# Weight slabs ahead of the gate results in the load queue at three unit changes of a feed-forward stage

## The edit

At the unit before each change of the K group (units 21, 25 and 29 of each layer), the two weight loads of the next unit are issued before the gate loads for `P_11` and `P_T1` instead of after them. All other units keep their order.

```diff
                     for n in range(N_UNITS):
                         g = STARTS.index(n + 1) if n + 1 in STARTS else 0
-                        if g:
-                            for q in (P_11, P_T1):
-                                for p in (A, B):
-                                    load_gates(g, q, p)
                         if n < LAST:
                             load_raw(n + 1, 0)
                             load_raw(n + 1, 1)
                         else:
                             load_slabs(sp, min(FIRST_LOAD[l + 1] + RR, len(LOADS)))
+                        if g:
+                            for q in (P_11, P_T1):
+                                for p in (A, B):
+                                    load_gates(g, q, p)
                         if 1 <= n <= FT:
                             store_gate(n - 1)
                         if g:
                             for q in (P_21, P_22):
                                 for p in (A, B):
                                     load_gates(g, q, p)
```

## What the kernel has to compute

```python
def conv_ffn(h, w_up_l, conv_w_l, conv_b_l, w_down_l, buf):
    u = h @ w_up_l                                  # 1024 -> 5632
    up = jnp.concatenate([buf.astype(u.dtype), u], axis=1)
    c = conv_b_l
    for j in range(CONV_W):                         # causal depthwise conv, width 3
        c = c + up[:, j:j + L] * conv_w_l[j]
    a, b = jnp.split(c, 2, axis=-1)
    y = (jax.nn.silu(a) * b) @ w_down_l             # 2816 -> 1024
```

## Where the time went without the edit

| | |
|---|---|
| time, median of 3 | 3350.73 us (3349.15 to 3352.57) |
| profiled execution | time 3351.13 us, span 3349.3 us |
| busy share PE / DVE / ACT / POOL | 91% / 67% / 45% / 35% |
| `gates` to `hl_f`, 24 loads of 516 KB | 5.6 us median from issue to landing |
| `w_raw` from the weight stream, 284 loads of 512 KB | 3.6 us median from issue to landing |
| `gates` from `f_c`, 44 stores of 516 KB | 2.8 us median from issue to landing |
| granted TensorE clock, 2985 to 2996 us, ahead of a change | 1.00 of full speed |
| granted TensorE clock, 2996 to 3054 us, across it | 0.80 of full speed |

### One profiled run, no edit

The page is one execution under the profiler, slowest core; times in us unless marked ns, Lnnn a source line. Parts: engine busy times, 40 slices in busy tenths (PEclk is TensorE's granted clock), DMA queues, the critical chain, the costliest instruction groups (busy, mean ns, idle before and its releaser), DMA issues. The chain is left out here.

```text
span 3349.3 us, 57862 instructions
## 1 busy us (share of the span) xinstructions
PE 3053.3 (91%) x23292; PEld 2903.8 (87%) x23292; DVE 2233.6 (67%) x3027; ACT 1498.5 (45%) x2616; POOL 1177.3 (35%) x664
## 2 busy tenths in 40 slices
PE   8999999999699999768889999999986999997677
PEld 8999789987599999768789997899876999997676
DVE  7887755443687777665587877563446877776665
ACT  6442554343455555433345426553434555554322
POOL 1111330111555555544411113301135555545443
PEclk9999999999799999889999999999998999998888
DMA  5112342216222223222321122421162222231223
GB/s 183 46 52 61 95 170 77 69 51 226 98 77 77 78 86 100 73 84 83 109 85 46 54 77 84 165 83 57 51 233 91 87 85 77 77 127 45 82 77 123
DMA packets 123304, 309.67 MB, mean 92 GB/s; under 512 B 9888, under 2 KB 69536, under 8 KB 119456
## 3 DMA queue, kind: packets, MB, share of 16 engines
q1 hardware_dynamic: 122752, 305.91, 27.4%
q10 hardware_dynamic: 288, 0.06, 0.0%
HBM read 245.91 MB, written 54.75 MB: 90 GB/s over the span
## 5 line engine op out<-in xcount | busy, mean ns | idle before, releaser
L325 PE MATMUL ps<-hh,w_hi 128*128 128x258 f32 (+3 forms) x4320 | 1352.0, 313 | 199.7 <-issue 73.2
L326 PE MATMUL ps<-hl,w_hi 128*128 128x258 f32 (+3 forms) x4320 | 1322.0, 306 | 0.0
L327 PE MATMUL ps<-hh,w_lo 128*128 128x258 f32 (+3 forms) x4320 | 1320.8, 306 | 0.0
L325 PEld LDWEIGHTS ps<-hh,w_hi 128*128 128x128 f32 x4320 | 835.3, 193 | 227.0 <-issue 167.7
L326 PEld LDWEIGHTS ps<-hl,w_hi 128*128 128x128 f32 x4320 | 837.4, 194 | 3.1 <-issue 0.5
L327 PEld LDWEIGHTS ps<-hh,w_lo 128*128 128x128 f32 x4320 | 834.7, 193 | 0.0
L310 POOL TENSOR_TENSOR w_lo<-w_raw,w_hi 128x1024 fp32r<-128x1024 f32 x134 | 349.8, 2614 | 1365.0 <-ACT w_hi L302 1365.0
L2262 POOL TENSOR_TENSOR w_lo<-w_lo_f,w_hi 128x512 fp32r<-128x512 f32 (+1 forms) x272 | 380.1, 1410 | 403.6 <-DVE w_lo_f L2921 301.9
L2262 POOL TENSOR_TENSOR w_lo<-w_raw,w_hi 128x512 fp32r<-128x512 f32 (+1 forms) x204 | 319.4, 1567 | 339.3 <-ACT w_hi L2625 336.2
L2625 ACT ACTIVATE w_hi<-w_lo_f 128x512 fp32r<-128x512 f32 (+1 forms) x272 | 167.8, 617 | 431.0 <-DVE w_lo_f L2921 430.8
L325 PE MATMUL ps<-Y_r,w_hi 128*128 128x258 f32 x1056 | 301.1, 285 | 16.4 <-ACT xT L2648 14.1
(11 more groups left out here) (381 smaller groups left out, 5085.4 us busy)
## 6 DMA issues: line engine op xcount, KB each, us to landing
w_raw<-in_w_stream SPq DMA_DIRECT2D x284, 512.0 KB, 3.6
gates<-f_c SPq DMA_DIRECT2D x44, 516.0 KB, 2.8
hl_f<-gates SPq DMA_DIRECT2D x24, 516.0 KB, 5.6
out_y_cols<-xT SPq DMA_DIRECT2D x6, 1376.0 KB, 8.4
xT<-out_y_cols SPq DMA_DIRECT2D x2, 4128.0 KB, 13.6
Y<-out_y_cols SPq DMA_DIRECT2D x12, 688.0 KB, 6.5
mem_keys<-in_cache_mem_k SPq DMA_DIRECT2D x6, 1024.0 KB, 5.3
Y<-in_cache_mem_k SPq DMA_DIRECT2D x6, 1024.0 KB, 8.0
```

Of the source, the lines that this page charges most:

```text
L325: nc.tensor.matmul(out, whi, mhi, start=start, stop=False, skip_group_check=reopened)
L326: nc.tensor.matmul(out, whi, mlo, start=False, stop=False, skip_group_check=reopened)
L327: return nc.tensor.matmul(out, wlo, mhi, start=False, stop=stop, skip_group_check=reopened)
```

## On the chip

About level: a run takes 0.23% more time than it did.

| | before | after |
|---|---|---|
| time, median of 20 | 3350.59 us (3345.75 to 3355.47) | 3358.94 us (3355.99 to 3363.39) |
| ratio to before, with its 95% interval | | 1.0023 (1.0016 to 1.003) |
| span of the profiled execution | 3349.3 us | 3357.6 us |

The account below looks back on a forecast made before the run. The prediction took VectorE to set the time at each layer's three changes, where TensorE runs dry. +8 us at the first change and -5 at the other two gave +3, 3354 us, range 3345 to 3363.

Parts of the forecast that it names:

- The route of the loss: First change of each layer: late loads for P_11 push silu, gate product and its store back by about 5 us.
- Its size: First change: about 5 us later, part absorbed as slabs no longer hold VectorE; +4 us per layer, +8 in all.
- The gain at the second and third change: Second and third change: first block combination falls into VectorE's slab wait; 1.4 and 1.2 us gained, -5 us over two layers.
- the estimate of the landing: Second and third change: gates for P_T1, now last of the six, land about where the slabs landed before.
- The sum: Whole kernel: +8 and -5 us give +3 us, 3354 us, no change within 0.2%.
- the band of 0.2% that was called likeliest: Whole kernel: time the same within 0.2%, chance 0.56, against 0.12 for faster and 0.32 for slower.
- The way to a slower end: Nothing of the first change's 5 us absorbed, later gates eat the other two changes' gains: 3361 us; slower had chance 0.32.

## Review

### Why the prediction held in its mechanism and missed in one term

**The main cause.** At the first change of each layer, the gate loads for P_11, the operand that the next unit's first product reads, stand behind two weight-slab issues that wait for their buffers, though the tiles that they fill were free. They go out 5.15 us later than before, counted from the same GpSimd operation at the start of the unit (+4.27 against -0.88 us in layer 1). The new order at that change alone cost 6.95 us (3358.44 against 3351.49); letting only the loads for P_11 out first, with all else as changed, gave 3349.48 us, no loss. The Trainium skill's page "DMA: Bandwidth & Descriptors", in "Anatomy of one DMA — SWDGE (gpsimd) path", says of DMA engines in general that a DMA's wait on a semaphore is spent on the issuing sequencer, before dispatch. The trace agrees for these loads, which SP issues: in layer 1 the gate issues start 0.11 us after the last slab issue ends.

**The route of the loss: right.** The prediction said that late loads for P_11 would push back ScalarE's silu, which stands behind the copies of them, VectorE's gate product and the product's store, behind which the loads for P_21 and P_22 stand, by about 5 us. In the profile of layer 1 the product and the store moved back 5.66 us and the loads for P_22 5.47; in layer 0 the product moved 7.4 us. With the silu put ahead of the copies of P_11 the changed kernel took 3355.84 us, 3.10 us less, while the same edit on the kernel before gave nothing (3351.04 against 3351.70). The rest of the loss, about 4 us, stayed: with the silu ahead, VectorE still began the combination that needs P_22 2.7 us later than before.

**Its size: right, in part by luck.** Of the 5 us, 4 were to remain per layer, 8 in all, because VectorE would no longer wait for slabs after the product. The first change alone cost 6.95 us; its stretch grew by 3.64 and 3.52 us in the two layers. In layer 1 of the whole change's profile the slab wait of 2.56 us after the product did vanish, and the combinations of P_T1 came only 3.55 us later. But a wait of 1.69 us for the gates of P_22 took that back: the combinations that need them came 5.28 us later. What was absorbed in the end came from a place that the prediction did not name: the four combinations from there on took 5.51 us instead of 6.82, and the subtractions behind them began 3.96 us later than before.

**The gain at the second and third change: the step that failed.** The prediction took 1.4 and 1.2 us per layer, 5 in all, because VectorE's first combination of slab blocks would fall into the old slab wait while the gates for P_T1 land "about where the slabs landed". (That combination took 1.19 and 1.01 us; for the 0.2 us above it no reason was given.) The slabs did land earlier, 5.2 us in layer 1's second change, and the block combination did fall into the wait. But the gates landed later than the slabs had. The new order at these two changes alone measured 3352.16 against 3351.49 us, so no gain (ratio 0.9995 to 1.0012). In layer 1's second change VectorE waited 10.31 us for slabs and then 4.89 us for gates, where it had waited 15.55 us for slabs. Counted from the second GpSimd low block of that unit (3114.78 us, before 3107.95), the last gates for P_T1 were there at +12.04 us (3126.82); before, the slabs were there at +10.18 (3118.13). The loads for P_11, which went out from -2.42 us before, had been held until the second slab's issue ended at 3116.42, and those for P_T1 behind them. So the estimate of the landing was 1.9 us short here, more than the gain of 1.4 us; in the third change of layer 1 it was 1.1 us short, and in layer 0 0.7 and 0.6. The pair of combinations that reads these gates ended, all in all, no sooner: between three profiles with the old order at these changes and four with the new, its mean end moved by -0.25 and +0.61 us in the second change of layers 0 and 1, and by -0.25 and 0.00 in the third.

**The sum.** +8 and -5 gave +3 us, 3354. Measured: +6.95 and +0.67 from the two parts, +8.35 for the whole. The time lies in the range of 3345 to 3363, and its ratio to before, 1.0023, a little outside the band of 0.2% that was called likeliest, though the interval from 1.0016 reaches into it. The way to a slower end that the prediction named, later gates eating the gains of the other changes, is half of what happened. Its other half, that nothing of the first change's 5 us is absorbed, did not happen.

**Open.** No run parts the wait of the slab issues from the bytes of the slabs in the queue. The trace puts 5.15 us of the 5.67 us by which the second copy of P_11 moved on the issue; but the loads of gates also took longer, a median of 7.1 us from issue to landing after and 5.6 before, and with the silu ahead the loads for P_22 went out 1.4 us earlier than before and still landed later. The small gain of the order with P_11 ahead, 2.01 us, is not clear of its interval.

### What to carry to other kernels

In a queue fed in program order, sort issues by when each is first allowed to go, not by which result is missed most: one that waits for a buffer holds every one behind it, here by 5.15 us. A long wait of an engine for one transfer, here 15.55 us, is no measure of what moving that transfer up will give, here nothing; ask what the engine needs next and whether that came from the place just taken. Before a load is put back, follow in program order what stands behind its first reader on that engine: here a copy for the next unit stood ahead of a silu of the present one.

### What the runs showed of the hardware

In the profiled execution after, in layer 1's first change, one GpSimd subtraction of 128x512 spans 13.32 us, while VectorE runs a row of five subtractions in 5.80 us and goes on without a gap:

```profile
3033.18 13.32 POOL L2262 TENSOR_TENSOR w_lo<-w_lo_f,w_hi 128x512 fp32r<-128x512 f32 x1 [7.36 <-ACT w_hi L2625]
...
3031.53 5.80 DVE L2903 TENSOR_TENSOR hl<-hl_f,hh 128x1032 fp32r<-128x1032 f32 x5
...
3044.10 1.23 DVE L2903 TENSOR_TENSOR f_t<-f_t_f,f_t 128x1032 fp32r<-128x1032 f32 x1
```

Before, at the same place, the two went side by side:

```profile
3023.58 1.85 POOL L2262 TENSOR_TENSOR w_lo<-w_lo_f,w_hi 128x512 fp32r<-128x512 f32 x1 [5.06 <-ACT w_hi L2625]
...
3021.94 10.14 DVE L2903 TENSOR_TENSOR hl<-hl_f,hh 128x1032 fp32r<-128x1032 f32 x5
```

VectorE took 1.16 us for each of the five instead of 2.03. The last row of the first block is the last of twelve VectorE operations, one right behind the other, that read two tiles each; it ends at 3045.33, and GpSimd's span ends 1.17 us later, about what such a subtraction takes by itself (1.28 us). So by the rows GpSimd stood until VectorE was through with them.

The profile of the first change alone did not show this, so it is no part of the main cause. The two executions were level when these subtractions began (+30.15 and +30.31 us from the ruler); from there the stretch of the one ended 1.21 us longer than before and that of the other 3.52, but one execution each does not show that this is why.

That the two engines hold each other up fits the Trainium skill's page "SBUF — State Buffer", in "Who interferes with whom": a VectorE operation with two SBUF inputs and a GpSimd operation that reads SBUF contend, and the port pair that they share is an exclusive lock. Why the two alternated in one execution, and VectorE kept ahead through twelve operations in the other, no run here tells. Spans on GpSimd are rough.
